# Chunk 0 of a gated merge: gate panel ahead of branch panel, product taken out of PSUM

### What does this kernel compute?

```python
xn = rms_norm_2(h, mix_norm[l])
proj = jnp.einsum("bsd,dp->bsp", xn, w_in[l]) + b_in[l]
q, k, v, cb, cc, cx, ga, gc = jnp.split(proj, splits, axis=-1)
attn = sliding_window_attention(q, k, v, sinks[l])
conv = cb * causal_depthwise_conv(cc * cx, conv_w[l])
merged = (jax.nn.sigmoid(ga) * jnp.einsum("bsc,cd->bsd", attn, w_attn_branch[l])
          + jax.nn.sigmoid(gc) * jnp.einsum("bsc,cd->bsd", conv, w_conv_branch[l]))
h = h + jnp.einsum("bsd,de->bse", merged, w_out[l])
```

### Which lines change?

For chunk 0 alone, the gate panel comes ahead of the branch panel, in the loads, in the weight splits and on TensorE. Its gates are evacuated first and go through the sigmoid; the two branch halves are then multiplied by them straight out of PSUM, where they had been copied to SBUF first, and the two products are added. Chunks 1 to 7 keep the old order and the old code. Panel numbers (and with them weight buffers and PSUM banks) follow the new order, so chunk 0's gate panel has the place of its branch panel and the other way round. For the last chunk, the call that took the gates is moved out of `merge` and stands just ahead of it, as before.

```diff
--- before.py
+++ after.py
@@ -433,12 +433,17 @@
             load_ffn(FFN1, w_gate[0], w_up[0], 0, w_down[0])
             for i, p in enumerate(IN2_ORDER):
                 load(IN2 + i, (IN2 + i) % 2, [cols(w_in_2[0], 256 * p), cols(w_in_2[0], 256 * p + P)])
-            with sp.Fori(0, KC) as i:
-                c = i * P
-                load(MIX2 + 2 * i, MIX2 % 2,
-                     [cols(w_attn_branch_2[0], c), cols(w_conv_branch_2[0], c)], 4)
-                load(MIX2 + 2 * i + 1, (MIX2 + 1) % 2,
-                     [cols(w_in_2[0], c + 2304), cols(w_in_2[0], c + 2304 + D)])
+            def load_branches(n, s, c):
+                load(n, s, [cols(w_attn_branch_2[0], c), cols(w_conv_branch_2[0], c)], 4)
+
+            def load_gates(n, s, c):
+                load(n, s, [cols(w_in_2[0], c + 2304), cols(w_in_2[0], c + 2304 + D)])
+
+            load_gates(MIX2, MIX2 % 2, 0)
+            load_branches(MIX2 + 1, (MIX2 + 1) % 2, 0)
+            with sp.Fori(1, KC) as i:
+                load_branches(MIX2 + 2 * i, MIX2 % 2, i * P)
+                load_gates(MIX2 + 2 * i + 1, (MIX2 + 1) % 2, i * P)
             load_pairs(OUT2, D // 256, w_out_2[0], 0)
             load_ffn(FFN2, w_up_2[0], w_up_2[0], F, w_down_2[0])
             for t in range(NT):
@@ -733,9 +738,10 @@
                         if part == 2:
                             add_bias(cx[:, m, :], n, m, 14 + 2 * half + m)
 
-            def gate_pair(m):
+
+            def gate_pair(m, behind=2):
                 for e in range(2):
-                    wait_apart(evacuated, 2 * MIX2 + 4 * m + 3 + e)
+                    wait_apart(evacuated, 2 * MIX2 + 4 * m + behind + 1 + e)
                     act.activation(gates[:, e, :], gates[:, e, :], ACT.Sigmoid,
                                    bias=col("b_in", 18 + KC * e + m)).then_inc(gate_done, 1)
 
@@ -743,7 +749,10 @@
                 act.wait_ge(mix_step, 3 * m + 3)
                 act.activation(chunk(g_hi, m), chunk(merged, m), ACT.Copy).then_inc(merged_hi, 1)
 
-            with act.Fori(0, KC - 1) as i:
+            ahead(MIX2, MIX2 % 2)
+            gate_pair(0, 0)
+            ahead(MIX2 + 1, (MIX2 + 1) % 2)
+            with act.Fori(1, KC - 1) as i:
                 ahead(MIX2 + 2 * i, MIX2 % 2)
                 gate_pair(i)
                 ahead(MIX2 + 1 + 2 * i, (MIX2 + 1) % 2)
@@ -1095,16 +1104,16 @@
                         part, half = CONV_PART[n]
                         take_in(n, m, n, (cb[:, 2 * half + m, :], cc[:, 2 * half + m, :], cx[:, m, :])[part])
 
-            def take_branches(m):
-                n = MIX2 + 2 * m
+            def take_branches(n, par):
                 for e in range(2):
                     dve.wait_ge(mm_done, 2 * n + e + 1)
-                    dve.tensor_copy(branch[:, e, :], bank(MIX2, e)).then_inc(evacuated, 1)
+                    dve.tensor_copy(branch[:, e, :], bank(par, e)).then_inc(evacuated, 1)
+
+            def take_gates(n, par):
+                for e in range(2):
+                    take_in(n, e, par, gates[:, e, :])
 
             def merge(m):
-                n = MIX2 + 2 * m + 1
-                for e in range(2):
-                    take_in(n, e, MIX2 + 1, gates[:, e, :])
                 for e in range(2):
                     dve.wait_ge(gate_done, 2 * m + e + 1)
                     dve.tensor_tensor(branch[:, e, :], branch[:, e, :], gates[:, e, :], ALU.mult).then_inc(mix_step, 1)
@@ -1117,12 +1126,22 @@
                 dve.tensor_tensor(chunk(g_lo, m), chunk(merged, m), low_of(chunk(g_hi, m)), ALU.subtract)\
                    .then_inc(merged_ready, 1)
 
-            with dve.Fori(0, KC - 1) as i:
-                take_branches(i)
+            take_gates(MIX2, MIX2)
+            for e in range(2):
+                dve.wait_ge(gate_done, e + 1)
+                dve.wait_ge(mm_done, 2 * (MIX2 + 1) + e + 1)
+                dve.tensor_tensor(branch[:, e, :], bank(MIX2 + 1, e), gates[:, e, :], ALU.mult).then_inc(evacuated, 1)
+            dve.wait_ge(evacuated, 2 * (MIX2 + 1) + 2)
+            dve.tensor_tensor(chunk(merged, 0), branch[:, 0, :], branch[:, 1, :], ALU.add).then_inc(mix_step, 3)
+            dve.wait_ge(mix_step, 3)
+            with dve.Fori(1, KC - 1) as i:
+                take_branches(MIX2 + 2 * i, MIX2)
+                take_gates(MIX2 + 2 * i + 1, MIX2 + 1)
                 merge(i)
-            take_branches(KC - 1)
+            take_branches(OUT2 - 2, OUT2 - 2)
             for m in range(KC - 1):
                 merged_low(m)
+            take_gates(OUT2 - 1, OUT2 - 1)
             merge(KC - 1)
             merged_low(KC - 1)
 
@@ -1401,18 +1420,18 @@
                     turn_probs(g - 1, p2)
                 beside_unit(BESIDE2[u + 1])
 
-            def branches(n):
+            def branches(n, par):
                 for m in range(2):
                     if static(n):
                         pe.wait_ge((heads_ready, conv_ready)[m], (8, 4)[m])
                     open_block(n, m)
                     for k in range(4):
-                        step(MIX2 % 2, [m], k, lambda m, k: G(m, 4 * m + k), k == 0, k == 3)
-
-            branches(MIX2)
-            panel(MIX2 + 1, MIX2 + 1, H)
+                        step(par % 2, [m], k, lambda m, k: G(m, 4 * m + k), k == 0, k == 3)
+
+            panel(MIX2, MIX2, H)
+            branches(MIX2 + 1, MIX2 + 1)
             with pe.Fori(1, KC) as i:
-                branches(MIX2 + 2 * i)
+                branches(MIX2 + 2 * i, MIX2)
                 panel(MIX2 + 2 * i + 1, MIX2 + 1, H)
 
             panel(OUT2, OUT2, G, merged_ready)
```

### What did one profiled run look like?

One profiled execution on the slowest core, in us unless ns is written; L12 is line 12 of the kernel. 1 busy time (PEld: TensorE's weight loads), 2 busy tenths in 40 slices (PEclk: granted clock), 3 DMA queues, 4 the chain that ended last, 5 costly groups with the idle time before them and its releaser, 6 DMA issues.

```text
span 1248.8 us, 16633 instructions
## 1 busy us (share of the span) xinstructions
PE 1213.4 (97%) x5568; PEld 985.2 (79%) x5568; DVE 629.6 (50%) x856; ACT 503.3 (40%) x728; POOL 553.0 (44%) x311
## 2 busy tenths in 40 slices
PE   7899899999999999999999999999999999999997
PEld 5677678888888888888777787788888888888876
DVE  6589955432134313466387422266677236632654
ACT  5234634543222222245366444544455234322444
POOL 4393123544444354454422356655455444443441
PEclk9899999999999999999999999999999999999999
DMA  6742113332333233234311133333233333333211
GB/s 188 108 124 89 38 42 94 101 99 74 114 101 96 89 102 101 72 94 118 88 51 52 51 101 101 109 110 106 80 100 101 102 95 90 101 101 102 84 51 67
DMA packets 219505, 115.14 MB, mean 92 GB/s; under 512 B 4195, under 2 KB 217921, under 8 KB 219457
## 3 DMA queue, kind: packets, MB, share of 16 engines
q1 hardware_dynamic: 219441, 114.50, 32.1%
q10 hardware_dynamic: 16, 0.00, 0.0%
HBM read 112.39 MB, written 2.10 MB: 92 GB/s over the span
## 4 chain that ended last, share of the span: by engine, by line
issue 41%; PE 33%; POOL 20%; DMA 2%; SPq 2%; DVE 1%; ACT 1%; POOLq 1%; DVEq 0%; ACTq 0%
PE ps L1151 33%; POOL w_lo L461 19%; DMA w_stage<-in_w_in 2%; SPq L427 1%; POOL mid L454 1%; DVE h_lo L786 0%; SPq L373 0%; POOLq L517 0%; ACT w_hi L541 0%; POOLq L459 0%; DVE xT L805 0%; DVE mid L1138 0%; ACT h_hi L567 0%; DVE mid L1007 0%; PE ps L1438 0%
## 5 line engine op out<-in xcount | busy, mean ns | idle before, releaser
L461 POOL TENSOR_TENSOR w_lo<-w_stage,w_hi 128x1024 fp32r<-128x1024 f32 x218 | 534.8, 2462 | 669.5 <-ACT w_hi L541 669.4
L1151 PE MATMUL ps<-h_hi,w_hi 128*128 128x512 f32 x1104 | 438.6, 397 | 1.8 <-POOL w_lo L461 1.3
L1151 PE MATMUL ps<-h_hi,w_lo 128*128 128x512 f32 x1104 | 431.3, 391 | 0.0
L1151 PE MATMUL ps<-h_lo,w_hi 128*128 128x512 f32 x1104 | 430.9, 390 | 0.0
L541 ACT ACTIVATE w_hi<-w_stage 128x1024 fp32r<-128x1024 f32 x218 | 226.8, 1055 | 356.8 <-PE ps L1151 351.4
L1151 PEld LDWEIGHTS ps<-h_hi,w_hi 128*128 128x128 f32 x1104 | 208.1, 189 | 51.7 <-issue 7.9
L1151 PEld LDWEIGHTS ps<-h_lo,w_hi 128*128 128x128 f32 x1104 | 208.2, 189 | 44.1 <-issue 2.2
L1151 PEld LDWEIGHTS ps<-h_hi,w_lo 128*128 128x128 f32 x1104 | 208.0, 188 | 44.1
L1151 PE MATMUL ps<-g_hi,w_hi 128*128 128x512 f32 x544 | 212.1, 390 | 4.8 <-DVE g_lo L1072 2.9
L1151 PE MATMUL ps<-g_lo,w_hi 128*128 128x512 f32 x544 | 211.7, 389 | 0.0
L1151 PE MATMUL ps<-g_hi,w_lo 128*128 128x512 f32 x544 | 211.6, 389 | 0.0
(11 more groups left out here) (139 smaller groups left out, 701.5 us busy)
## 6 DMA issues: line engine op xcount, KB each, us to landing
w_stage<-in_w_up SPq DMA_DIRECT2D x66, 512.0 KB, 3.8
w_stage<-in_w_in SPq DMA_DIRECT2D x50, 512.0 KB, 3.9
w_stage<-in_w_down SPq DMA_DIRECT2D x32, 512.0 KB, 3.6
w_stage<-in_w_gate SPq DMA_DIRECT2D x22, 512.0 KB, 3.8
w_stage<-in_w_out SPq DMA_DIRECT2D x16, 512.0 KB, 3.6
w_stage<-in_w_down SPq DMA_DIRECT2D x16, 384.0 KB, 3.1
mid<-in_x SPq DMA_DIRECT2D x8, 256.0 KB, 6.3
w_stage<-in_w_attn_branch SPq DMA_DIRECT2D x8, 256.0 KB, 2.7
```

What stands on the lines that cost most here:

```text
L461: pool.tensor_tensor(w_lo[:, s, c], w_stage[:, s, c], low_of(w_hi[:, s, c]), ALU.subtract).then_inc(w_lo_ready, 1)
L1151: ins = pe.matmul(bank(par if banks is None else banks, m), a, b, start=first and i == 0, stop=last and i == 2)
```

### How fast was the old version?

| What | Before |
|---|---|
| time, median of 3 runs (lowest to highest) | 1251.33 us (1251.23 to 1254.84) |
| profiled execution, its own time | 1250.63 us |
| profiled execution, span | 1248.8 us |
| granted TensorE clock, mean, as a share of full speed | 0.994 |
| TensorE matmul busy | 1213.4 us, 97% |
| VectorE busy | 629.6 us, 50% |
| ScalarE busy | 503.3 us, 40% |
| GpSimd busy | 553.0 us, 44% |
| HBM read and written | 112.39 MB, 2.10 MB |

### What happened to the run time?

The edit hardly moved the run time (-0.38%).

The changed kernel takes 1249.1 us (median of 13 runs, 1245.57 to 1251.4) against 1252.38 us for the kernel before (median of 13 runs, 1250.2 to 1255.52). The ratio is 0.9962 with a 95% interval of 0.995 to 0.9975, so it is faster by 4.8 us, between 3.1 and 6.3 us (the ratio times 1252.38 us). The profiled execution took 1247.56 us, with a span of 1245.8 us.

A forecast was written before the change was run, and what follows sets the result against it. The prediction took TensorE to bound the kernel. Its terms, 3.17 us and 0.4 us, summed to 3.6 us off 1251.3, giving 1247.7, taken as 1247.8 us, between 1246.6 and 1249.4.

The forecast's parts named there:

- The main cause: Chunk 0's branch panel in block 2's merge: its wait for the convolution goes with the gate panel first, gaining 3.17 us.
- The first small wait: TensorE at chunk 1's gate panel: the first of seven waits for a low weight part goes, about 0.4 us.
- The products out of PSUM: Chunk 0's copies that become products out of PSUM: VectorE's work, which is not the limit, so worth nothing.
- The rival way to a slower kernel: Chunk 1's weights come late, TensorE waits 7 us, time about 1254.9 us; slower by over 0.3% had chance 0.04.
- The sum: Whole kernel: 3.17 + 0.4 = 3.6 us gained, 1251.3 to 1247.7 us, a gain of 0.29%; 1247.8 taken.

### Why was the prediction right?

**The main cause.** In the kernel before, TensorE came to chunk 0's branch panel while VectorE and ScalarE still finished the convolution, and stood idle for 2.88 us in the middle of it. The panel took 8.62 us instead of 5.44. The change gained mainly by covering this wait: 3.18 of the 3.60 us that TensorE won in the merge. In the changed kernel the gate panel, which needs only the normalised input, fills that time: the convolution is ready at 699.23 us and the branch panel begins at 704.37. The old order with that wait alone taken away had a merge stretch (first matmul of the merge to first of the output projection) of 133.87 us against 137.05, so the wait is worth 3.18 us; the kernel that keeps the new order but waits for the convolution ahead of the gate panel took 1260.02 us against 1253.95 for the kernel before, so the order without the cover gains nothing. The prediction said 3.17 us for this term.

**The first small wait.** The prediction said that one of the seven waits of 0.2 us for a low weight part would go, since two branch panels now stand between the gate panels of chunks 0 and 1, and gave 0.4 us for it. It went, and six stayed, for the reason given: the weights of chunk 1's gate panel are split after chunk 0's sigmoids, and the first of their low parts was ready 0.1 us ahead of that panel in the kernel before, which had waited for it, and 3.5 us ahead of it in the changed one. The wait was worth 0.50 us: 0.36 us in chunk 1's branch panel with the idle time behind it, and 0.14 us in the gate panel, whose first matmul after an idle time takes 0.49 us instead of 0.39. The prediction had it too small because one of its two readings, 16.68 us from the start of chunk 0's gate panel to the start of chunk 1's, ends before those 0.14 us, and because it counted 16.36 us for 72 matmuls that take 16.32 (10.88 + 5.44). With ScalarE's first pass written out and the old order kept, the panel with its wait took 5.70 us instead of 5.80, so up to 0.1 of the 0.50 us can be due to that and not to the order; the new order without it was not run. A wait that the list shows as 0.2 us costs more than twice that between the matmuls around it.

**The products out of PSUM.** The prediction gave nothing for multiplying chunk 0's branches straight out of PSUM. With the branches copied to SBUF first, as before, and the rest as in the changed kernel, the merge stretch was 133.47 us against 133.45, and the ratio 0.9963 against 0.9962.

**The rival way to a slower kernel.** The prediction named the risk that the weights of chunk 1 come late, since its branch weights get their buffer one short panel ahead of use and its gate weights wait behind the new sigmoids. The trace shows no wait at either panel of chunk 1: the branch panels of chunks 0 and 1 (48 matmuls) take 10.88 us, from 704.37 to 715.25, and chunk 1's gate panel (48) another 10.88 us, to 726.13.

**The sum.** 3.6 us were predicted, and the merge stretch fell by 3.60 us. That close a match is partly luck: the small wait was worth 0.1 us more than predicted, and the panels from chunk 2 on took 0.08 us more where nothing was expected. The time, 1249.1 us, lies in the range of 1246.6 to 1249.4, 1.3 us over the predicted 1247.8 and 0.3 us below its upper end. That is not a smaller gain: the kernel before had a median of 1251.33 us in the three runs that the forecast started from and 1252.38 in thirteen. By the ratio the gain is 4.8 us (3.1 to 6.3), and 3.6 lies inside. The clock may account for what lies between them. With a mean granted clock of 0.994, seven of the 30 later runs of the kernel before took 1250.8 us on average, and three of the changed kernel's took 1246.9: 3.8 us less. With 0.992, three took 1251.3 and four 1248.5: 2.8 us less. But 12 of those 30 runs had a clock of 0.988 or less, against one of the changed kernel's 13. Whether the change has a part in that was not tested. The forecast held a change within 0.3% to be likelier (0.56) than a larger gain (0.40); the measured gain is 0.38%, and its interval (0.25% to 0.5%) holds both.

**What it missed.** The prediction did not see that ScalarE would lose 13 table loads of 1.28 us. It cost the forecast nothing: the kernel before with the same 13 loads gone, by writing out the first pass of ScalarE's merge loop and nothing else, took 1254.84 us against 1253.95, ratio 1.0 (0.9983 to 1.0018), with a merge stretch of 137.03 us.

### What carries over to other kernels?

Where the engine that sets the pace goes over from one stage to the next and waits for the last result of the one behind it, look in the next stage for work that doesn't need it, and put one block of that ahead, long enough to cover the wait: 10.9 us of it covered a wait of 2.9 us here, for the first pass alone, and the later passes kept their order. Price such a wait by the starts of the matmuls around it rather than by the idle time in the list (3.18 us for 2.88, and 0.50 us for 0.20). Busy time taken from an engine that the pace-setting one hardly waits for (16.6 us of ScalarE's here) does not shorten the kernel: it was worth 0.02 us of the merge stretch.

### What did the runs show of the hardware?

**A longer idle time also cost clock.** The windows of the kernel in the new order that waits for the convolution ahead of chunk 0's gate panel: us, TensorE busy (instructions), granted clock, DMA share, GB/s.

```profile
694.00:698.00 4.00, 3.65 (x17) 1.00 0.46 130
698.00:702.00 4.00, 0.00 (x0) 0.82 0.00 1
702.00:706.00 4.00, 2.79 (x7) 0.50 0.45 131
706.00:710.00 4.00, 4.00 (x16) 0.83 0.00 0
710.00:714.00 4.00, 4.00 (x19) 1.00 0.00 0
```

TensorE stood idle for 5.56 us, and the granted clock fell to 0.50 of full speed, the lower of its two levels (1.2 against 2.4 GHz). From the first matmul behind the idle time to the second it took 0.59 us, and the next eight starts came 0.43 us apart instead of 0.23. These nine took 4.00 us, from 703.21 to 707.21, where 2.04 would do: 1.96 of the 2.09 us by which this gate panel (12.97 us) was longer than the changed kernel's (10.88 us). In the profile of the kernel before, the clock stayed at 1.00 after the idle 2.88 us. The Trainium skill ("TensorE: Matmul & The Clock Gate", section "What's actually happening") says that a gate halves the clock according to how busy the array has lately been; this trace agrees, with 0.50 in the window from 702 to 706 us.

**The same dips, elsewhere, go with the spread of the runs.** Windows from 150 to 170 us, in the attention of block 1, which the change doesn't touch: us, busy time of PE, PEld, DVE, ACT and POOL with their instructions, granted clock, DMA share, GB/s. First the kernel before, then the changed one.

```profile
150.00:170.00 20.00, 14.98 (x102) 11.13 (x103) 11.74 (x39) 8.28 (x23) 0.00 (x0) 0.91 0.09 27
```

```profile
150.00:170.00 20.00, 15.60 (x97) 11.63 (x98) 11.24 (x38) 8.40 (x23) 0.00 (x0) 0.83 0.09 27
```

The changed kernel's runs with a mean granted clock of 0.994 took 1247.33, 1245.57 and 1247.88 us, and those with 0.988, 0.989 and 0.990 took 1250.74, 1249.65 and 1251.4 us. The profiles show where such time goes. The first 200 us, TensorE alone: of the kernel before, then of the one in the old order with the wait taken away.

```profile
0.00:200.00 200.00, 178.60 (x874) 0.97 0.40 99
```

```profile
0.00:200.00 200.00, 179.08 (x861) 0.95 0.40 96
```

In the three profiles with 0.97 in these 200 us the merge began at 693.25, 693.41 and 693.49 us, and in the three with 0.95 at 696.27, 697.49 and 697.52; from 200 to 690 us the clock was 1.00 in all six. A gain of 3.6 us is no larger than that, which is why the merge stretch says more here than one time does.

**Table loads hang on how the loop is written.** Groups of table loads on ScalarE: line, count, busy time, mean ns of one, idle time before them. First the kernel before, then the changed one.

```profile
L541 ACT ACT_TABLE_LOAD x15 | 19.2, 1283 | 0.3
...
L739 ACT ACT_TABLE_LOAD x7 | 9.0, 1283 | 37.6 <-DVE mid L774 37.6
```

```profile
L546 ACT ACT_TABLE_LOAD x8 | 10.3, 1283 | 0.3 <-issue 0.2
...
L745 ACT ACT_TABLE_LOAD x1 | 1.3, 1283 | 0.0
```

A table load is an instruction of ScalarE's that the kernel's source does not write; in these traces each took 1.28 us. In the kernel before, every pass of the merge loop loads a table ahead of its first copy (L541) and another ahead of its first sigmoid (L739). With the first pass written out ahead of the loop there are none left inside it (the one at L745 stands in the pass written out), and 13 x 1.283 = 16.7 us go; writing the pass out was enough, in the kernel before as well. The Trainium skill ("ScalarE activation tables: per-element evaluation and per-set limits", section "Table sets in the compiler and the runtime") says that the loads are placed block by block. That fits a load at the head of each pass, where the table left by the code ahead of the loop was another than the one left by the pass itself; that this is the reason was only argued here.
